# Prompt attention of a decoder step: value product with tokens on the partitions, probabilities divided after it

### What is the reference?

```python
# one layer, a prompt of 1024 tokens and 8x4 sample tokens; all f32
[xr | gate | q | k | v] = rmsnorm(x) @ w_in
y_rnn  = rg_lru(causal_conv(xr)) * gelu(gate)
y_attn = mix_patterns([dilated_pattern(q, k, v, w, d) for w, d in ((128, 1), (512, 4), (2048, 16))])
# = sum_j mult_ij * exp(s_ij - max_i) * v_j / sum_j mult_ij * exp(s_ij - max_i),   8 heads of 64
x = x + concat(rmsnorm(y_rnn), rmsnorm(y_attn)) @ w_out
x = x + peer(rmsnorm(x))   # per token: top 16 of product keys for 8 heads, rows of expert_u and expert_v gathered
y = rmsnorm(x)
```

### Which lines change?

The probabilities are no longer divided before they are transposed; TensorE's transposes wait for VectorE's product and sum instead. In the value product the transposed probabilities (128x128) become the weights and the 64 value columns of one head the moving data, so that the tokens stand on the partitions and the two heads side by side. ScalarE divides at the copy out of PSUM, 64 columns per head, and one turn of the loop later TensorE transposes the 128x128 result of the pair, which ScalarE copies to where it stood before. The ring of PSUM banks takes one entry more per round, and the loop one turn more. The sums are kept in eight slots instead of four. In the first wave ScalarE's first such copy waits until SyncE is in the stage.

```diff
 def attend(nc, a, c, far, ctx, door, stage, tiles, yaT, take, banks, pace_of, here=None, masks=None, fetch=None, weights=None):
-    PAIRS, NT, LAG_T, LAG_O = HEADS // 2, len(tiles), 2, 3
+    PAIRS, NT, LAG_T, LAG_O, LAG_Y = HEADS // 2, len(tiles), 2, 3, 4
     KL, DUOS = (tiles[-1] + 1) * P, HEADS // 2 * len(tiles)
     NCH = -(-KL // HALF)
     length = lambda d: (tiles[d % NT] + 1) * P
     chunks = lambda d: [(lo, min(lo + HALF, length(d))) for lo in range(0, length(d), HALF)]
 
     at = {}
-    for k in range(DUOS + LAG_O):
+    for k in range(DUOS + LAG_Y):
         if k < DUOS:
             for x in range(len(chunks(k))):
                 for h in range(2):
             for h in range(2):
                 for x in range(len(chunks(k - LAG_T))):
                     at["T", k - LAG_T, h, x] = len(at)
-        if k >= LAG_O:
+        if 0 <= k - LAG_O < DUOS:
             at["O", k - LAG_O] = len(at)
+        if k >= LAG_Y:
+            at["Y", k - LAG_Y] = len(at)
     pace = pace_of([1] * len(at))
...
-    stat = take("stat_a", [P, 4, 8])
+    stat, o_tok = take("stat_a", [P, 8, 8]), take("o_pair", [P, 2, P])
     held = lambda d, h: prob[:, 2 * (d % 3) + h, 0:length(d)]
     slot = lambda d, h, x: probT[:, (2 * (d % 2) + h) * NCH + x, :]
-    of = lambda d, h, x: stat[:, 2 * (d % 2) + h, x:x + 1]
+    of = lambda d, h, x: stat[:, 2 * (d % 4) + h, x:x + 1]
...
         def turn(d, h, x):
             n, (lo, hi) = at["T", d, h, x], chunks(d)[x]
-            pe.wait_ge(p_ready, 2 * d + h + 1)
+            pe.wait_ge(den_ready, 2 * d + h + 1)
             ring.room(pe, n)
             for b in range(0, hi - lo, P):
                 last = nc.tensor.transpose(ring.bank(n)[:, b:b + P], held(d, h)[:, lo + b:lo + b + P], c.ident[:])
             ring.room(pe, n)
             for b in range(blocks):
                 for h in range(2):
-                    last = nc.tensor.matmul(ring.bank(n)[HD * h:HD * h + HD, 0:P], v_of(p, b, h),
-                                            slot(d, h, b // 4)[:, b % 4 * P:b % 4 * P + P],
-                                            start=(b == 0), stop=(b == blocks - 1))
+                    last = nc.tensor.matmul(ring.bank(n)[:, HD * h:HD * h + HD], slot(d, h, b // 4)[:, b % 4 * P:b % 4 * P + P],
+                                            v_of(p, b, h), start=(b == 0 and h == 0), stop=(b == blocks - 1),
+                                            skip_group_check=True)
             last.then_inc(ring.made, 1)
+
+        def turn_back(d):
+            n = at["Y", d]
+            pe.wait_ge(o_kept, 2 * d + 2)
+            ring.room(pe, n)
+            nc.tensor.transpose(ring.bank(n)[:, 0:P], o_tok[:, d % 2, :], c.ident[:]).then_inc(ring.made, 1)
 
         pace.pe(pe, -1)
         door.enter(pe)
         n = 0
-        for k in range(DUOS + LAG_O):
+        for k in range(DUOS + LAG_Y):
             if k < DUOS:
                 for x in range(len(chunks(k))):
                     for h in range(2):
                         turn(k - LAG_T, h, x)
                         pace.pe(pe, n)
                         n += 1
-            if k >= LAG_O:
+            if 0 <= k - LAG_O < DUOS:
                 values(k - LAG_O)
+                pace.pe(pe, n)
+                n += 1
+            if k >= LAG_Y:
+                turn_back(k - LAG_Y)
...
-        def norm(d, h):
-            act.wait_ge(rden_ready, 2 * d + h + 1)
-            nc.scalar.activation(held(d, h), held(d, h), ACT.Copy, scale=of(d, h, 4)).then_inc(p_ready, 1)
+        def keep_values(d):
+            n = at["O", d]
+            ring.filled(act, n)
+            if here and d == 0:
+                act.wait_ge(rows_out, 1)
+            if d >= 2:
+                ring.filled(act, at["Y", d - 2])
+            for h in range(2):
+                act.wait_ge(rden_ready, 2 * d + h + 1)
+                nc.scalar.activation(o_tok[:, d % 2, HD * h:HD * h + HD], ring.bank(n)[:, HD * h:HD * h + HD],
+                                            ACT.Copy, scale=of(d, h, 4)).then_inc(o_kept, 1)
+            act.wait_ge(o_kept, 2 * d + 2)
+            act.sem_inc(ring.freed(n), 1)
 
         def keep(d, h, x):
             n, (lo, hi) = at["T", d, h, x], chunks(d)[x]
         pace.act(act, -1)
         door.enter(act)
         n = 0
-        for k in range(DUOS + LAG_O):
+        for k in range(DUOS + LAG_Y):
             if k < DUOS:
                 for x in range(2 * len(chunks(k))):
                     pace.act(act, n)
                     n += 1
                 for h in range(2):
                     exps(k, h)
-            if 1 <= k <= DUOS:
-                for h in range(2):
-                    norm(k - 1, h)
             if 0 <= k - LAG_T < DUOS:
                 for h in range(2):
                     for x in range(len(chunks(k - LAG_T))):
                         pace.act(act, n)
                         keep(k - LAG_T, h, x)
                         n += 1
-            if k >= LAG_O:
+            if 0 <= k - LAG_O < DUOS:
                 pace.act(act, n)
-                d, n = k - LAG_O, n + 1
-                ring.filled(act, at["O", d])
-                nc.scalar.activation(yaT[:, d // NT, d % NT * P:d % NT * P + P], ring.bank(at["O", d])[:, 0:P],
-                                     ACT.Copy).then_inc(ring.freed(at["O", d]), 1)
-        ring.emptied(act, at["O", DUOS - 1])
+                n += 1
+                keep_values(k - LAG_O)
+            if k >= LAG_Y:
+                pace.act(act, n)
+                d, n = k - LAG_Y, n + 1
+                ring.filled(act, at["Y", d])
+                nc.scalar.activation(yaT[:, d // NT, d % NT * P:d % NT * P + P], ring.bank(at["Y", d])[:, 0:P],
+                                     ACT.Copy).then_inc(ring.freed(at["Y", d]), 1)
+        ring.emptied(act, at["Y", DUOS - 1])
...
                                            accum_out=of(d, h, 3)).then_inc(den_ready, 1)
             dve.wait_ge(den_ready, 2 * d + h + 1)
+            if d >= 4:
+                dve.wait_ge(o_kept, 2 * (d - 4) + h + 1)
             nc.vector.reciprocal(of(d, h, 4), of(d, h, 3)).then_inc(rden_ready, 1)
```

More of the change, by code:

```diff
@@ L969, in attend @@
     probT = take("probT", [P, 4 * NCH, HALF])
-    stat = take("stat_a", [P, 4, 8])
+    stat, o_tok = take("stat_a", [P, 8, 8]), take("o_pair", [P, 2, P])
     held = lambda d, h: prob[:, 2 * (d % 3) + h, 0:length(d)]
     slot = lambda d, h, x: probT[:, (2 * (d % 2) + h) * NCH + x, :]
-    of = lambda d, h, x: stat[:, 2 * (d % 2) + h, x:x + 1]
+    of = lambda d, h, x: stat[:, 2 * (d % 4) + h, x:x + 1]
     kq_landed, v_landed = ([s.sem(f"{x}_landed{i}") for i in range(2)] for x in ("kq", "v"))
-    masks_landed = s.sem("masks_landed")
-    top_ready, exp_done, den_ready, rden_ready, p_ready = (
-        s.sem(x) for x in ("top_ready", "exp_done", "den_ready", "rden_ready", "p_ready"))
+    masks_landed, rows_out = s.sem("masks_landed"), s.sem("rows_out")
+    top_ready, exp_done, den_ready, rden_ready, o_kept = (
+        s.sem(x) for x in ("top_ready", "exp_done", "den_ready", "rden_ready", "o_kept"))
     def pool_part(pool):
@@ L994, in sp_part @@
         if here:
+            sp.sem_inc(rows_out, 1)
             fetch(sp)
@@ L1012, in sp_part @@
                 load_keys(k // NT + 1)
-            if k >= LAG_O and (k - LAG_O) % NT == NT - 1 and (k - LAG_O) // NT + 2 < PAIRS:
+            if 0 <= k - LAG_O < DUOS and (k - LAG_O) % NT == NT - 1 and (k - LAG_O) // NT + 2 < PAIRS:
                 ring.filled(sp, at["O", k - LAG_O])
@@ L1019, in sp_part @@
                     n += 1
-            if k >= LAG_O:
-                pace.sp(sp, n)
-                n += 1
+            for lag in (LAG_O, LAG_Y):
+                if 0 <= k - lag < DUOS:
+                    pace.sp(sp, n)
+                    n += 1
     def pe_part(pe):
@@ L1175, in dve_part @@
                     n += 1
-            if k >= LAG_O:
-                pace.dve(dve, n)
-                n += 1
+            for lag in (LAG_O, LAG_Y):
+                if 0 <= k - lag < DUOS:
+                    pace.dve(dve, n)
+                    n += 1
         dve.wait_ge(rden_ready, 2 * DUOS)
```

### What does the profiler show before the change?

How to read it: one execution, slowest core, us unless ns; L and a number is a source line. 1 busy time by engine, 2 the same in 40 slices (tenths; PEclk the granted TensorE clock), 3 DMA queues, 4 the chain that set the end, 5 groups by cost and what they waited for, 6 DMA issues and landing times.

```text
span 3336.8 us, 28712 instructions
## 1 busy us (share of the span) xinstructions
PE 2033.5 (61%) x8758; PEld 801.3 (24%) x8758; DVE 2156.7 (65%) x5536; ACT 708.1 (21%) x1342; POOL 2079.2 (62%) x2144
## 2 busy tenths in 40 slices
PE   8989367563989577555765556435643654465433
PEld 4444132221654133211321212001210111021000
DVE  5445798895666677523564968756775686568643
ACT  3362122222233354201220212101210121011001
POOL 0200577776666676634565777777777777777774
PEclk9989688776999788766887678767756775587666
DMA  5332899999999999999999999999999999999997
GB/s 174 118 139 82 309 394 396 391 372 413 401 419 418 417 417 377 390 390 371 417 417 422 401 417 419 419 419 420 419 415 419 418 413 415 420 416 411 411 420 284
DMA packets 347558, 1251.34 MB, mean 375 GB/s; under 512 B 43259, under 2 KB 49403, under 8 KB 343053
## 3 DMA queue, kind: packets, MB, share of 16 engines
q0 software_dynamic: 304128, 1107.43, 82.5%
q1 hardware_dynamic: 43276, 142.07, 11.2%
HBM read 1219.39 MB, written 29.96 MB: 374 GB/s over the span
## 4 chain that ended last, share of the span: by engine, by line
POOL 25%; DMA 20%; DVE 18%; issue 12%; PE 12%; ACT 3%; DVEq 0%; ACTq 0%; POOLq 0%
POOL v_rows L1828 14%; POOL u_rows L1815 11%; DMA u_rows<-expert_u,idx 11%; DVE u_rows L1974 8%; DMA v_rows<-expert_v,idx 7%; PE y_acc L1900 3%; PE pair L1584 2%; PE pair L2107 1%; DMA arena<-cache_kT 1%; PE pair L614 1%; DMA arena<-cache_v_old 1%; PE pair L1052 1%; PE pair L1031 1%; DVE arena L1137 1%; DVE arena L2190 1%
## 5 line engine op out<-in xcount | busy, mean ns | idle before, releaser
L1974 DVE CUSTOM_DVE_ANT_0 u_rows<-u_rows,xb 128x1024 f32<-128x1024 f32 x1056 | 1272.8, 1215 | 590.3 <-DMA u_rows<-expert_u,idx 576.6
L1815 POOL DMA_INDIRECT u_rows<-expert_u,idx x1056 | 1019.9, 966 | 658.5 <-issue 265.5
L1900 PE MATMUL y_acc<-v_rows,w_sel 128*32 128x512 f32 x4192 | 786.3, 885 | 919.7 <-DMA v_rows<-expert_v,idx 860.1
L1828 POOL DMA_INDIRECT v_rows<-expert_v,idx x1048 | 1020.6, 974 | 471.5 <-issue 312.9
L1900 PEld LDWEIGHTS y_acc<-v_rows,w_sel 128*32 128x32 f32 x4192 | 150.0, 141 | 1415.4 <-issue 876.1
L2107 PE MATMUL pair<-arena 128*128 128x512 f32 x576 | 284.2, 629 | 0.0
L1932 ACT ACTIVATE acts<-dots 128x8 f32<-128x8 f32 x132 | 27.4, 208 | 854.5 <-DVE dots L1974 853.8
L614 PE MATMUL pair<-arena 128*128 128x272 f32 (+1 forms) x576 | 151.8, 422 | 1.8 <-DVEq L787 1.6
L2107 PEld LDWEIGHTS pair<-arena 128*128 128x128 f32 x576 | 107.9, 201 | 170.0 <-issue 170.0
L2135 PE MATMUL pair<-arena,selx 128*128 128x64 f32 x264 | 59.0, 394 | 119.9 <-DVE arena L2257 90.9
L614 PEld LDWEIGHTS pair<-arena 128*128 128x128 f32 x576 | 109.6, 193 | 49.5 <-issue 28.4
(11 more groups left out here) (298 smaller groups left out, 2464.9 us busy)
## 6 DMA issues: line engine op xcount, KB each, us to landing
u_rows<-expert_u,idx POOLq DMA_INDIRECT x1056, 10.8
v_rows<-expert_v,idx POOLq DMA_INDIRECT x1048
arena<-w_in_tiles SPq DMA_DIRECT2D x32, 512.0 KB, 6.4
arena<-w_query_by_group SPq DMA_DIRECT2D x8, 2048.0 KB, 19.9
arena<-cache_kT SPq DMA_DIRECT2D x8, 1792.0 KB, 16.2
arena<-cache_v_near SPq DMA_DIRECT2D x8, 1024.0 KB, 11.4
arena<-x_prompt SPq DMA_DIRECT2D x12, 512.0 KB, 6.6
arena<-cache_v_old SPq DMA_DIRECT2D x8, 768.0 KB, 11.7
```

The lines of the kernel that those rows point to most:

```text
L1815: nc.gpsimd.indirect_dma_start(self.u_rows[:, n % U_SLOTS, :], None, a["expert_u"][0], bass.IndirectOffsetOnAxis(ap=self.idx[:, n:n + 1], ...
L1828: nc.gpsimd.indirect_dma_start(rows, None, a["expert_v"][0], bass.IndirectOffsetOnAxis(ap=self.idx[:, n:n + 1], axis=0)).then_inc(landed, 16)
L1900: last = nc.tensor.matmul(self.acc[g * BAND:(g + 1) * BAND, half:half + HALF], self.w_sel[:, b % 2, n, :], self.value_slot(TB * b + n)[0][ ...
L1974: nc.vector.tensor_tensor_reduce(out=self.u_rows[:, n % U_SLOTS, :], in0=self.u_rows[:, n % U_SLOTS, :], in1=self.xb[:, n // BAND % 2, :], ...
```

### How long did it take before?

| what | before |
|---|---|
| median of 3 (lowest to highest) | 3347.36 us (3345.23 to 3348.52) |
| the profiled execution: time, span | 3338.62 us, 3336.8 us |
| busy over the span: PE, PEld, DVE, ACT, POOL | 61%, 24%, 65%, 21%, 62% |
| mean DMA rate, mean granted clock of TensorE | 375 GB/s, 0.767 |
| `attend`, first wave (banks and pair) | about 167 to 222 us |
| `attend`, second wave (pair alone) | about 1119 to 1378 us |

### What happened to the run time?

Change in run time: +0.55%.

| | before | after |
|---|---|---|
| median of 6 (lowest to highest) | 3348.93 us (3345.23 to 3353.63) | 3366.48 us (3362.55 to 3372.93) |
| ratio, 95% interval | | 1.0055 (1.0043 to 1.0066) |
| profiled execution: time, span | 3338.62, 3336.8 us | 3372.93, 3371.1 us |

The change costs 17.5 us (3366.48 - 3348.93). The two profiled executions lie 34 us apart, twice as much, since that of before is quicker than its six timed ones and that of after the slowest of its six.

What follows compares the result with a forecast made beforehand. Bounds: in the first wave nearly full ScalarE and TensorE, in the second the gathers, hiding most added work. First wave 0 to 4 us later, second net 0 to 5; sum 4 us later, 3351 us, range 3338 to 3365.

Steps and rivals of the forecast that it cites:

- The TensorE time of the product: Value product in both attention waves: 160 instructions cost 8 us more in the first, 416 cost 21 to 42 us in the second.
- The first wave: First wave's attention: ScalarE wins 8 us, TensorE loses 8 us on value instructions and 5 on transposes; ends 0 to 4 later.
- The premise that no transfers run beside this wave: First wave's attention, before the gathers: no transfers beside it, so what it gains or loses should reach the end.
- Most of both hides under the gathers; net 0 to 5 us: Second wave: 34.8 us of division wait go, value instructions add 21 to 42; gathers hide most, leaving 0 to 5 us.
- a vanished wait of 34.8 us for the division: Second wave: the 34.8 us that TensorE waits for the division go.
- no engine was full: Second wave, where the gathers fall short at 369 GB/s: no engine is full.
- The extra entry in the ring of two PSUM banks: Second wave: the added entry ties up one of two banks in each round; no separate size given.
- The sum: Whole kernel: 4 us later, 3351 us, no change by 0.2%; range 3338 to 3365, chance of same 0.46.
- Its own way to the slow side: Second wave: longer TensorE rounds and two-bank ring hold up token steps; half of 21 to 42 us gives 3363; chance 0.32.
- Its way to the fast side: ScalarE's order alone held first wave, division's wait the second: 8 us and some shortfall, about 3336 us; chance 0.22.

### Why was the prediction wrong?

**The main cause.** The turned value product is what makes the change slower. With everything else of the change kept and the product alone put back (values as weights), the kernel took 3329 us, ratio 0.9946 (0.9929 to 0.9964) to before. So the turned product costs 37 of the changed kernel's 3366 us, and the rest of the change gives 20. Turned alone in the kernel before, the product brought 3400 us, 50 more than before. TensorE is busy with it for 28.7 us more in the second wave (61.0 against 32.3) and 7.7 us more in the first, 36.4 us in all. That this is so near to 37 is partly luck: with 128 value columns moving in each product instead of 64, TensorE was busy with it nearly as long, 58.0 us in the second wave, and the kernel took 3354 and 3358 us in two sets of runs, 24 and 29 over 3329. The other 8 to 12 us went with a lower granted clock (see the open point below).

**The TensorE time of the product: right.** The prediction took 0.07 us an instruction before and 0.12 (full clock) to 0.24 (half) after, so 8 us more in the first wave and 21 to 42 in the second. Measured were 0.12 at full and 0.22 at half clock, 7.7 and 28.7 us. The reason is the weights: before, 64 value columns were loaded as weights and 128 columns moved, now 128 columns are loaded and 64 moved. Given 128 moving columns behind the same weights, the product's busy time stayed (58.0 against 61.0 us), so the loads set its rate. Whether the loads or the 128 moving columns set it before, no run tells. The Trainium skill, "TensorE: Matmul & The Clock Gate", section "LDWEIGHTS (loading the stationary operand)", has load time go with the columns loaded and not with the rows; its formula gives, as an estimate, 53 ns for 64 columns and 107 ns for 128. At full clock the trace comes near: 1.75 / 28 = 0.063 and 3.32 / 28 = 0.119 us an instruction. At half clock 0.22 us was measured, which that formula does not give; there the measurement decides.

**The first wave: right on the whole.** ScalarE was to win 8 us, TensorE to lose 13, and the wave to end 0 to 4 us later. ScalarE's busy time from 166 to 224 us fell from 46.9 to 40.6 us; TensorE took 7.7 us more for the product and 4.7 for the new transposes; the last value product started at 221.3 us, before at 221.9. With the change in the first wave alone the kernel took 3347 us, ratio 0.9997 (0.9986 to 1.0009), so this wave cost nothing outside some 5 us to either side. Where it ends in one execution goes with the granted clock: in another of the changed kernel the last product started at 228.7 us, at a clock of 0.79 from 166 to 224 us in place of 0.91. Two effects pull against each other: with the product put back the last one starts 6.7 us earlier than before (215.2 us), with the product turned and the old division kept 15 us later; but the clock was 0.91 in the one and 0.71 in the other, where before had 0.85, so part of both numbers may be the clock. The premise that no transfers run beside this wave holds from about 196 us only: over 166 to 224 us the DMA moved 174 GB/s before.

**"Most of both hides under the gathers; net 0 to 5 us": the step that failed.** In the second wave the prediction set 21 to 42 us of added TensorE time and a vanished wait of 34.8 us for the division against each other, and let GpSimd's gathers of expert rows cover most of both. They cover little of either: the product cost 37 us, and what else was changed gave 20. Of the vanished wait, 24.0 us came back as a wait of TensorE for VectorE's sums. With the product put back the DMA moved 412 GB/s from 1105 to 1440 us, before 401, after 369, with the turned product and the old division 354: most of what the attention's TensorE work takes is lost to the gathers. The window that the prediction itself quoted, 369 GB/s where 417 are reached elsewhere, pointed to it, for before the change the gathers already waited 36.3 us for the engines from 1105 to 1360 us; little cover was left. That no engine was full, PE at 50 of 70 us, was no argument. Each engine does attention and token steps in one program order. A product of 32 instructions takes 3.7 to 7.1 us, before 1.9 to 3.1, and holds back the scores that VectorE waits for and the matmuls of the next token step; the gathers wait for the buffers that the token steps of both engines free. From 1105 to 1360 us VectorE waited 49.4 us for scores before, 64.9 after, 44.8 with the product put back. The gathers' two waits in that stretch, for rows of expert_u on VectorE and of expert_v on TensorE, go with the times, but for the kernel without the turning transpose, which waits less than its time would suggest:

| kernel | the two waits of the gathers | median time |
|---|---|---|
| changed, product put back | 31.4 us | 3329.3 us |
| first wave alone changed | 36.2 us | 3347.3 us |
| before | 36.3 us | 3348.9 us |
| changed, no turning transpose | 38.4 us | 3354.5 us |
| changed, 128 columns moving (two sets) | 48.2, 47.6 us | 3353.8, 3357.9 us |
| changed (two sets) | 51.9, 50.9 us | 3366.5, 3365.5 us |
| before, product turned | 64.8 us | 3400.0 us |

On the chain of work that ended last, followed from 1105 to 1440 us, the product holds 16.9% after and 7.4% before, 57 against 25 us.

**The extra entry in the ring of two PSUM banks: named, without a price of its own.** Without the turning transpose, its copy and its entry the changed kernel took 3354.5 us, 12 less, and is still slower than before, 1.0021 (1.0010 to 1.0032). The transposes keep TensorE busy for 5.3 us in the second wave, and the product was busy for 53.5 us there in place of 61.0, at a higher granted clock. These 12.8 us leave nothing for the bank itself; no run shows that it costs anything.

**The sum.** The prediction gave 3351 us and a range to 3365; 3366.5 came. Its own way to the slow side, half of the added 21 to 42 us getting through, gave 3363. It had the mechanism and put too little of it on the path. Its way to the fast side, 3336 us for the division's leaving, was close to what all but the product gave, 3329 us.

**Open.** With 128 columns moving instead of 64 the kernel was 12 and 8 us quicker than the changed one in two sets of runs; 12 of 13 runs of the changed kernel took 3362.4 us or more, 21 of 22 with 128 columns 3361.8 or less. With 128 columns the granted clock was 0.85 to 0.89 from 1255 to 1395 us against 0.71 to 0.79 (before: 0.78 and 0.83). That the clock is the reason is likely, but it is read from two profiled executions of each, and what held it up is not shown.

### What carries over to other kernels?

Cost a matmul by the weight columns it loads as well as by the columns it moves: here swapping its operands turned a 64-column load into one of 128 and nearly doubled the time of the f32 product, 32.3 to 61.0 us. The Trainium skill, "Perfetto Trace Analysis", section "Identifying the Most-Contended Engine", calls matmul busy time a poor measure of how near TensorE is to its roofline and takes the FLOPs reached and the busy share of the weight loads instead. In this trace the loads show the cost as plainly as the busy time does: 28.5 us of the second wave's product before, 59.3 after. And before letting a stream of transfers cover added work, look at its rate in that very stretch and at what it waits for: where it is below what it reaches elsewhere and waits for the engines, as here, the work is already on the path.

### What did the runs show of the hardware?

- Moving 128 columns instead of 64 behind 128x128 f32 weights was free (58.0 and 61.0 us busy for 416 instructions), and the granted clock was higher, 0.88 and 0.85, then 0.89 and 0.85, against 0.78 and 0.71, then 0.79 and 0.76, over the same 140 us of the span.
- At half clock the weight loads slow down as well: 0.22 us an instruction in a stretch with the granted clock at 0.50 (1.2 GHz), 0.12 at 1.00 (2.4 GHz).
- A divided copy of 64 columns on ScalarE took 0.31 us, the plain copy of 128 columns 0.28; half the columns bought nothing.
- The first wave of one and the same kernel ended 7 us apart in two executions, its last product at 221.3 and 228.7 us, with granted clocks of 0.91 and 0.79 from 166 to 224 us. Where a stage ends in one trace is to be read beside its clock.
